# The first down slot taken in bank order, and four turned query rows set one behind the other

## What was changed

The first down slot loses its own order of column tiles. Before, it took tiles 2, 3, 6 and 7 first, and waited for the reads of the last gate and up tile ahead of tile 0. Now both waits stand ahead of the slot and every slot but the last goes through tiles 0 to 7. Further on, all four query rows are turned one behind the other ahead of the value products; before, rows 2 and 3 were turned between the two value tiles.

```diff
-DOWN_ORDER = (2, 3, 6, 7, 0, 1, 4, 5)
...
+            pe.wait_ge(*tile_read("fg", FF_TILES - 1))
+            pe.wait_ge(*tile_read("fu", FF_TILES - 1))
             g0 = SLOT_OF["down"]
             for s in range(FF_TILES // 2):
                 slot_ready(g0 + s)
 
                 pe.wait_ge(sem("hid_low"), 2 * s + 2)
                 final = s == FF_TILES // 2 - 1
-                order = [(j, c) for c in range(KD) for j in range(2)] if final else [(j, c) for j in range(2) for c in DOWN_ORDER]
-                for n, (j, c) in enumerate(order):
-                    if s == 0 and n == DOWN_ORDER.index(0):
-                        pe.wait_ge(*tile_read("fg", FF_TILES - 1))
-                        pe.wait_ge(*tile_read("fu", FF_TILES - 1))
+                order = [(j, c) for c in range(KD) for j in range(2)] if final else [(j, c) for j in range(2) for c in range(KD)]
+                for j, c in order:
                     last = split_products(ps[:, c, :], g0 + s, j * D + c * P, hids[:, 2 * s + j, :, :], s == 0 and j == 0,
                                           final and j == 1)
...
-            for s in range(2):
+            for s in range(4):
                 turn_rows("q2", s)
             for b in range(2):
                 w = min(P, WIN - b * P)
...
                 last.then_inc(sem("tiles_done"), 1)
                 if b == 0:
-                    for s in (2, 3):
-                        turn_rows("q2", s)
                     pe.wait_ge(*tile_read("kv", 0))
                     mm(ps[:, PV, 0:WIN], perm, k2[:, :], start=True, stop=True).then_inc(sem("swapped"), 1)
```

## What the kernel has to compute

```python
def swiglu(x, w_gate, w_up, w_down):                       # first block, 2816 hidden features
    return (jax.nn.silu(x @ w_gate) * (x @ w_up)) @ w_down

x = x + swiglu(rmsnorm(x, ffn_norm_w[l]), w_gate[l], w_up[l], w_down[l])
...
h = rmsnorm_2(x, norm1_g[l])                               # second block
z = h @ w_in[l] + b_in[l]
glu_val, glu_gate, q, k, v, g_conv, g_attn = jnp.split(z, [c0, c1, c2, c3, c4, c5], axis=-1)
q = rope(q.reshape(B, S, N_Q_HEADS, HEAD_DIM), positions)
k = rope(k.reshape(B, S, N_KV_HEADS, HEAD_DIM), positions)
...
h2 = rmsnorm_2(x, norm2_g[l])
x = x + peer(h2, ...)                                      # product keys choose 128 experts for each position
```

## Where the time went without the edit

| | us |
|---|---|
| median of 3 runs | 672.8 |
| lowest and highest run | 672.46, 673.23 |
| the profiled execution's own time | 673.53 |
| its span on the slowest core (core 4) | 671.4 |
| spans of the 8 cores | 660.7 to 671.4 |
| TensorE matmul busy | 588.5 (88%) |
| VectorE busy | 398.1 (59%) |
| ScalarE busy | 231.9 (35%) |
| TensorE busy / span, 260 to 284 us | 24.00 / 24.00, granted clock 1.00 |
| TensorE busy / span, 284 to 304 us | 19.36 / 20.00, granted clock 1.00 |
| TensorE busy / span, 304 to 400 us | 96.00 / 96.00, granted clock 1.00 |
| granted clock, 400 to 440 and 440 to 480 us | 0.81 and 0.73 |
| DMA share, 480 to 671 us | 0.95 |

### Its profile

How to read it: one execution, slowest core, us unless ns; L and a number is a source line. 1 busy time by engine, 2 the same in 40 slices (tenths; PEclk the granted TensorE clock), 3 DMA queues, 4 the chain that set the end, 5 groups by cost and what they waited for, 6 DMA issues and landing times.

```text
span 671.4 us, 10132 instructions; the slowest of 8 cores (660.7 to 671.4 us)
## 1 busy us (share of the span) xinstructions
PE 588.5 (88%) x4066; PEld 455.9 (68%) x4066; DVE 398.1 (59%) x750; ACT 231.9 (35%) x470; POOL 146.4 (22%) x144
## 2 busy tenths in 40 slices
PE   2999999999999999999999999994895997555664
PEld 1898899766999999999999989883621222111111
DVE  3747362463469999986443764247776664545444
ACT  4632452245554555534343726131211100000001
POOL 0000000000204444530013750014241442323200
PEclk9999999999999999999999998887675887999787
DMA  8931131233566666966899989995999999999994
GB/s 248 337 134 64 63 126 63 70 119 103 207 233 218 245 218 225 305 246 235 288 327 344 346 291 328 342 326 158 321 342 339 343 342 322 334 344 339 341 337 160
DMA packets 24399, 169.05 MB, mean 252 GB/s; under 512 B 2848, under 2 KB 2976, under 8 KB 4384
## 3 DMA queue, kind: packets, MB, share of 16 engines
q1 hardware_dynamic: 14848, 101.28, 44.2%
q0 software_dynamic: 9360, 67.11, 29.6%
q10 hardware_dynamic: 144, 0.01, 0.0%
HBM read 168.12 MB, written 0.26 MB: 251 GB/s over the span
## 4 chain that ended last, share of the span: by engine, by line
PE 70%; DMA 16%; DVE 7%; issue 2%; ACT 1%; another core or an unknown queue 1%; POOL 1%; SPq 0%; DVEq 0%; POOLq 0%
DMA gath<-in_experts,idx 15%; PE ps L1009 14%; PE ps L1355 9%; PE ps L997 7%; PE ps L1010 6%; PE ps L1069 5%; PE ps L1568 5%; PE ps L1038 5%; PE ps L1253 3%; PE ps L1557 3%; PE ps L1204 2%; DMA xT<-in_x 2%; PE ps L1269 1%; PE ps L1109 1%
## 5 line engine op out<-in xcount | busy, mean ns | idle before, releaser
L1568 PE MATMUL ps<-gath,weighed 128*64 128x512 f32 x256 | 83.0, 732 | 51.5 <-DVE weighed L2127 51.5
L2119 DVE CUSTOM_DVE_ANT_0 product<-gath,ps 128x1024 f32<-128x1024 f32 x64 | 78.2, 1221 | 58.6 <-DMA gath<-in_experts,idx 47.0
L1609 DVE TENSOR_TENSOR parts<-ring,parts 128x2048 fp32r<-128x2048 f32 x38 | 87.3, 2300 | 24.8 <-ACT parts L561 24.7
L1009 PE MATMUL ps<-hws,parts 128*128 128x384 f32 x352 | 101.3, 361 | 0.0
L1010 PE MATMUL ps<-hws,parts 128*128 128x192 f32 x352 | 88.4, 251 | 0.0
L528 POOL DMA_INDIRECT gath<-in_experts,idx x63 | 59.8, 950 | 123.1 <-PE ps L1568 98.0
L561 ACT ACTIVATE parts<-ring 128x2048 fp32r<-128x2048 f32 x38 | 72.4, 1908 | 31.7 <-PE ps L1010 19.4
L1568 PEld LDWEIGHTS ps<-gath,weighed 128*64 128x64 f32 x256 | 14.2, 152 | 81.5 <-DVE weighed L2127 78.7
L948 ACT ACTIVATE gelus<-dots 128x1 f32<-128x1 f32 x64 | 13.0, 203 | 160.3 <-DVE dots L2119 160.3
L1010 PEld LDWEIGHTS ps<-hws,parts 128*128 128x128 f32 x352 | 67.3, 191 | 0.0
L1009 PEld LDWEIGHTS ps<-hws,parts 128*128 128x128 f32 x352 | 66.1, 188 | 0.0
(11 more groups left out here) (285 smaller groups left out, 963.6 us busy)
## 6 DMA issues: line engine op xcount, KB each, us to landing
ring<-in_w_slots SPq DMA_DIRECT2D x83, 1024.0 KB, 7.5
extra<-in_w_slots SPq DMA_DIRECT2D x7, 1024.0 KB, 15.3
xT<-in_x SPq DMA_DIRECT2D x2, 512.0 KB, 10.5
xT<-in_x SPq DMA_DIRECT2D x1, 1024.0 KB, 13.1
bias<-in_rel_tiles SPq DMA_DIRECT2D x1, 1024.0 KB, 22.4
skT<-in_sub_keys SPq DMA_DIRECT2D x1, 1024.0 KB, 10.7
gath<-in_experts,idx POOLq DMA_INDIRECT x63, 25.7
cst<-in_cst SPq DMA_DIRECT2D x1, 512.0 KB, 18.8
```

The lines of the kernel that those rows point to most:

```text
L1009: mm(to[:, 0:2 * WIN], high, x.rearrange("p a n -> p (a n)"), start=start, stop=False, skip_group_check=True)
L1568: last = mm(ps[OWN * half:OWN * half + OWN, 0, :], weighed[:, g % QUADS, :], gath[:, GATHER_BUFFERS[g % GATHERS], at:at + 512], start=Fals ...
L1609: dve.tensor_tensor(parts[:, BUFFER[g], :], ring[:, BUFFER[g], :], parts[:, HIGH[g], :].bitcast(F32), ALU.subtract).then_inc(sem("w_low"), 1)
L2119: dve.tensor_tensor_reduce(product[:, :], gath[:, b, 0:D], ps[:, SCORES + 2 * (g % 2):SCORES + 2 * (g % 2) + 2, :].rearrange("p a n -> p ( ...
```

## On the chip

Run time stayed within half a per cent, up by 0.3%.

| | before, us | changed, us |
|---|---|---|
| median of 6 runs | 672.83 | 674.88 |
| lowest and highest run | 672.46, 673.28 | 673.89, 675.60 |
| the profiled execution's own time | 673.53 | 675.60 |
| its span on the slowest core | 671.4 (core 4) | 673.5 (core 7) |
| spans of the 8 cores | 660.7 to 671.4 | 667.2 to 673.5 |

The ratio of changed to before is 1.003, with a 95% interval of 1.0020 to 1.0041: the change makes the kernel 2.05 us slower.

What follows compares the result with a forecast made beforehand. TensorE was taken to bound the stretch where the change acts, with transfers setting the pace from the first gather. +1.1 us less 0.3 us, plus 1.5 us, gave +2.3 us on 672.8 us: 675.1 us, range 673.4 to 676.6 us.

Steps and rivals of the forecast that it cites:

- Taking the down slot in bank order uncovers a wait: First down slot: TensorE again begins at about 290.87 us, and 1.08 us of products come behind the wait: +1.1 us.
- A later wait gives 0.3 us back: Near 304 us: TensorE's 0.3 us wait for VectorE's split of a weight slot is given back, leaving +0.8 us.
- The four turned rows in a row make a new wait: Query rows near 352 us: turns 2 and 3 wait for ScalarE's reads, value products begin at 353.9 us: +1.5 us.
- What TensorE loses there reaches the end in full: From the change to the end: the loss travels to routing and first gather (457.64 us); a later start isn't caught up.
- The other side, a pause that gives clock back: Last third: pauses give TensorE's clock 1 us more than they cost, or cores spread better: 671.5 us; faster by over 0.2%: 0.06.

## Afterwards

### Why the prediction was right

The forecast was 675.1 us (673.4 to 676.6); the kernel took 674.88 us, 2.05 us over before (ratio 1.003, 1.0020 to 1.0041). The main cause is the second part, 1.53 us of longer way from the last key product to the last score product (15.38 to 16.91 us, on every core to 0.1 us), because TensorE waits for ScalarE there; the down slot adds 0.59 us.

- **Taking the down slot in bank order uncovers a wait (forecast +1.1 us): right.** Four tile products, one pair of instructions every 0.29 us, had run while VectorE finished a 2.29 us weight split and then read the last up tile. With them gone, TensorE's wait grew from 0.4 to 1.5 us. In starts of products: the gap between the pair ahead of the wait and the one behind it grew from 0.82 to 1.91 us, which is +1.09 us. The cause is shown by a kernel in which VectorE reads the tile before it splits the weights: the wait fell from 1.5 to 0.7 us, and the stretch from the last up to the last down product by 0.45 us.
- **A later wait gives 0.3 us back: right in kind, too small.** Some 13 us further on, TensorE had waited for another weight split, and no longer does. VectorE began the splits there 12.71 us behind the start of the last up product pair in both kernels, so they didn't wait for TensorE, as the forecast said. The record of that wait says 0.27 us, but it counts from the modelled end of the product ahead of it. From start to start two pairs stood 0.73 and 0.37 us apart in place of 0.29 us each, so 0.52 us were lost there before and are saved now. That is the term that was mis-sized: the forecast had 1.1 - 0.3 = 0.8 us for the down slot, 1.09 - 0.52 = 0.57 us come out of the starts, and the stretch from the last up to the last down product grew by 0.59 us. With the down slot as the only change the kernel took 671.34 us against 671.16 of the kernel before on the same chip.
- **The four turned rows in a row make a new wait (forecast +1.5 us): right, 1.53 us.** Turns 2 and 3 go to the two PSUM tiles of turns 0 and 1, and ScalarE has to copy row 3 and read those first. The value products began 1.98 us behind the first turns in place of 0.22, and 0.21 us of turns no longer stood behind them, which is 1.55 us. With tiles of their own for turns 2 and 3 the stretch fell by 0.87 us; the 0.66 us that stayed come from the place alone, as turn 3 waits for ScalarE's copy of row 3, which 16 value products had covered. The forecast saw the sum and didn't part it. With the turns in a row as the only change the kernel took 674.01 us against 671.16.
- **What TensorE loses there reaches the end in full: right, within the scatter.** The stretches of both parts add up to 2.12 us, and the median moved by 2.05. The way from the first gather to the end took 212.2 us before and 212.5 us after, as the mean of the cores. A delay of 8.9 us by work put in the same place made the kernel 12.3 us slower than before (9.3 to 15.5), where 11.0 us would be all of it with the change's own 2.1.
- **The other side, a pause that gives clock back: didn't come.** The change's own waits of 1.5 and 1.1 us left the granted clock at 1.00, in the windows that hold them and up to 400 us. Behind a pause of 9.4 us put in the same place it was lower: on the slowest core 16 products ran at 0.50 of full speed and took 3.62 us in place of 1.95. The Trainium skill says in "TensorE: Matmul & The Clock Gate", Part 1, that the throttled state is the default and activity releases it, which this run agrees with. From 400 to 440 us all eight cores of the changed kernel were at 0.81 or 0.82; before, two cores were at 1.00, and their way from the last score product to the first gather took 84.6 and 84.9 us in place of 90.4 to 90.8. They weren't the slowest cores of their run, so these 5.8 us on each of them aren't in the 2.05 us.

What stays open: on the chips of the experiments the intervals of the times were 3 to 6 us wide, so that the shares of 0.59 and 1.53 us are shown by the stretches in the traces more than by the total times of single parts. Much of that scatter is the clock. Taking only executions in which every core had a mean granted clock of 0.94 or more, the medians move from that of the kernel before on the same chip as follows.

| what was changed | executions: before, this | median moved by, us | due by the stretches, us |
|---|---|---|---|
| the down slot alone | 22, 8 | -0.1 | 0.6 |
| the query rows alone | 22, 6 | +1.9 | 1.5 |
| both, turns 2 and 3 in tiles of their own | 22, 10 | +1.4 | 1.2 |
| both, VectorE's read ahead of its split | 22, 9 | +1.7 | 1.7 |
| both, with 80 more product instructions | 7, 3 | +11.6 | 11.0 |
| both, with the pause of 9.4 us | 7, 4 | +13.0 | 12.1 |

All of them lie within 1 us of what the stretches say. Resampled, the +1.9 us of the query rows has a 95% interval of 0.9 to 2.3 us, so that part costs time clear of scatter; the -0.1 us of the down slot has one of -0.7 to +0.8 us, so its 0.6 us don't show in a total time of their own. The changed kernel itself can't be sorted this way: in all six executions its cores had 0.919 to 0.942.

### What to carry to other kernels

When an engine has to wait for a tile to be read, the work that can go into free tiles belongs under that wait, and the order of a loop that looks arbitrary may be what puts it there; measure the cover by what runs between the end of one stage and the release of the next. With two buffers in turn, of four steps one behind the other the third and fourth wait for the reader, as turn 2 did here for 1.1 us, so put independent work between the pairs. And size a wait from start to start of the instructions around it: the idle time of a pipelined engine's record was 0.27 us where 0.52 us were lost.

### What the runs showed of the hardware

- In the kernel before, TensorE's granted clock was 1.00 on all eight cores from 188 to 289 us, where TensorE was busy for 100.6 to 101.0 of 101 us. It fell to 0.81 only behind 390 us, in the second block, on six of its cores; in the changed kernel all eight were at 0.81 or 0.82 from 400 to 440 us, and in the profiled executions of all six kernels of the experiments, on two other chips, all eight were at 1.00 there. On the first die of the kernel before, cores 0 and 1 were at 0.81 from 400 to 440 us and cores 2 and 3 at 1.00:

```profile
400.00:440.00 40.00, 39.98 (x550) 36.00 (x548) 14.29 (x31) 14.56 (x36) 0.28 (x1) 0.81 0.99 333
...
400.00:440.00 40.00, 39.94 (x548) 35.94 (x546) 13.66 (x31) 15.00 (x37) 0.97 (x2) 0.81 1.00 335
...
400.00:440.00 40.00, 38.54 (x615) 34.26 (x613) 15.39 (x32) 16.60 (x42) 2.78 (x2) 1.00 0.99 335
...
400.00:440.00 40.00, 38.54 (x616) 34.26 (x613) 15.16 (x42) 16.74 (x40) 2.78 (x2) 1.00 1.00 333
```

  These are the windows of cores 0, 1, 2 and 3 in turn; the clock is the third figure from the right. The Trainium skill describes in "TensorE: Matmul & The Clock Gate", Part 1, a peak-current limiter that takes a whole die to 13/16 (0.81) once three of its cores run dense matmuls. The level agrees with this trace. That it takes the whole die doesn't, as two cores of one die stayed at 1.00, nor does it show in the first 289 us, with all eight cores busy; the measurement decides.
- The lower clock came to cores in pairs. Of the 98 executions behind the experiments' ratios, on two chips, 29 had cores with a mean granted clock under 0.94: always both cores of the pair 0 and 1, 2 and 3, 4 and 5 or 6 and 7, in 25 of them one pair alone, in the other four two pairs. The slowest core was each time one of these. On the chip with more executions, those of the kernel before that had such a pair took 672.6 to 676.5 us, and the others 669.6 to 671.9 us.
- On some cores one of ScalarE's reads of a turned routing query came some 5 to 7 us late, with nothing in the trace that released it (6.88 us of idle time on core 4 of the kernel before, ended by another core or an unknown queue), and TensorE waited 5.6 us for it. What delayed it stays open. In the kernel before this happened on cores 4 to 7, and from the first gather to the end they took 210.4 to 213.8 us, cores 0 to 3 without such a delay 211.6 to 213.6 us. It shows no cost at the end, as the gathers were already under way.
